# One Z bank and two PB banks in stick-breaking attention, and a later router-logit evacuation

## What was changed

In attention, Z goes from two PSUM buffers to one, and PB from one to two, chosen by the unit's parity. In the router stage, the addition that takes the logits out of PSUM moves from the end of stage c of tile `n-2` to a stage d of its own, issued after the statistics and norm (stage b) of tile `n-1`.

```diff
-        Zb = [ps[:, 0:1024], ps[:, 1024:2048]]
-        PBp = ps[:, 2048:3072]
+        Zs = ps[:, 0:1024]
+        PBs = [ps[:, 1024:2048], ps[:, 2048:3072]]
         Op_ = ps[:, 3072:4096]
...
-                P.add("pe", lambda e, a=a, b=b: e.matmul(Zb[zb][:, a:b], lhsT=NKTp[:, h, kb * 128:(kb + 1) * 128],
+                P.add("pe", lambda e, a=a, b=b: e.matmul(Zs[:, a:b], lhsT=NKTp[:, h, kb * 128:(kb + 1) * 128],
                                                          rhs=QT[:, m, hf * 1024 + a: hf * 1024 + b], start=True, stop=True),
-                      reads=["NKTp", "QT"], writes=[("Z", zb)])
-            P.add("act", lambda e: e.activation(out=Eb[zb][:, c0:], in_=Zb[zb][:, c0:], func=AF.Exp, scale=-1.0),
-                  reads=[("Z", zb)], writes=[("E", zb)])
+                      reads=["NKTp", "QT"], writes=["Z"])
+            P.add("act", lambda e: e.activation(out=Eb[zb][:, c0:], in_=Zs[:, c0:], func=AF.Exp, scale=-1.0),
+                  reads=["Z"], writes=[("E", zb)])
...
-                P.add("pe", lambda e, a=a, b=b: e.matmul(PBp[:, a:b], lhsT=triU, rhs=SPb[zb][:, a:b], start=True, stop=False),
-                      reads=[("SP", zb), "cbf"], writes=["PB"])
+                P.add("pe", lambda e, a=a, b=b: e.matmul(PBs[zb][:, a:b], lhsT=triU, rhs=SPb[zb][:, a:b], start=True, stop=False),
+                      reads=[("SP", zb), "cbf"], writes=[("PB", zb)])
...
-            P.add("act", lambda e: e.activation(out=Ab[zb][:, c0:], in_=PBp[:, c0:], func=AF.Exp, scale=-1.0),
-                  reads=["PB"], writes=[("A", zb)])
+            P.add("act", lambda e: e.activation(out=Ab[zb][:, c0:], in_=PBs[zb][:, c0:], func=AF.Exp, scale=-1.0),
+                  reads=[("PB", zb)], writes=[("A", zb)])
...
+
+        def f_stage_d(i):
             P.add("dve", lambda e: e.tensor_tensor(out=LOG[:, i, :], in0=ps[:, 3072:3108], in1=br_bc, op=ALU.add),
                   reads=["br_bc"], writes=["LOG", "psL"])
...
                 f_stage_c(n - 2)
             if 0 <= n - 1 < NT:
                 f_stage_b(n - 1)
+            if 0 <= n - 2 < NT:
+                f_stage_d(n - 2)
```

More of the change, by code:

```diff
@@ L437, in stage2 @@
             for (a, b) in pieces(c0):
-                P.add("pe", lambda e, a=a, b=b: e.matmul(PBp[:, a:b], lhsT=triU, rhs=SPb[zb][:, a:b], start=True, stop=False),
-                      reads=[("SP", zb), "cbf"], writes=["PB"])
+                P.add("pe", lambda e, a=a, b=b: e.matmul(PBs[zb][:, a:b], lhsT=triU, rhs=SPb[zb][:, a:b], start=True, stop=False),
+                      reads=[("SP", zb), "cbf"], writes=[("PB", zb)])
                 if not first:
-                    P.add("pe", lambda e, a=a, b=b: e.matmul(PBp[:, a:b], lhsT=ones_bf, rhs=Sb[:, a:b], start=False, stop=False),
-                          reads=["S", "cbf"], writes=["PB"])
-                P.add("pe", lambda e, a=a, b=b: e.matmul(PBp[:, a:b], lhsT=NKTp[:, h, kb * 128:(kb + 1) * 128],
+                    P.add("pe", lambda e, a=a, b=b: e.matmul(PBs[zb][:, a:b], lhsT=ones_bf, rhs=Sb[:, a:b], start=False, stop=False),
+                          reads=["S", "cbf"], writes=[("PB", zb)])
+                P.add("pe", lambda e, a=a, b=b: e.matmul(PBs[zb][:, a:b], lhsT=NKTp[:, h, kb * 128:(kb + 1) * 128],
                                                          rhs=QT[:, m, hf * 1024 + a: hf * 1024 + b], start=False, stop=True),
-                      reads=["NKTp", "QT"], writes=["PB"])
+                      reads=["NKTp", "QT"], writes=[("PB", zb)])
             c0b = (c0 // 512) * 512
```

## The computation

```python
# attention, per head, causal: s < t
z = q @ k.T * scale
log_beta = log_sigmoid(z)
log_rem = where(causal, log_sigmoid(-z), 0)
later = cumsum(log_rem, reverse=True) - log_rem
a = where(causal, exp(log_beta + later), 0)
out = a @ v
...
x = layer_norm(ALPHA * x + merged @ w_o)
# router and experts on the normed x
group_probs = softmax(x @ w_rg + b_rg);  expert_logits = x @ w_re + b_re
y = sum over experts e of combine[:, e] * ((silu(x @ w_eg[e]) * (x @ w_eu[e])) @ w_ed[e])
x = layer_norm(ALPHA * x + y + sigmoid(x @ w_pg) * (p @ w_pp))
```

## Baseline

| what | value |
|---|---|
| time, median of 2 runs | 4237.87 us (4224.53 and 4251.22) |
| profiled execution's own time | 4224.61 us |
| its span on the slowest core | 4223.1 us (cores 4201.6 to 4223.1) |
| TensorE matmul busy | 3582.0 us, 85% of the span |
| VectorE busy | 1538.2 us, 36% |
| ScalarE busy | 962.7 us, 23% |
| GpSimd (POOL) busy | 712.4 us, 17% |
| 620 to 670 us, in attention | of 50 us: TensorE 32.62, ScalarE 35.62, POOL 14.80, granted clock 0.87 |
| chain that ended last | line 772 42%, line 788 21%, lines 414, 422 and 449 8% together |

### One profiled run, no edit

The page is one execution under the profiler, slowest core; times in us unless marked ns, Lnnn a source line. Parts: engine busy times, 40 slices in busy tenths (PEclk is TensorE's granted clock), DMA queues, the critical chain, the costliest instruction groups (busy, mean ns, idle before and its releaser), DMA issues.

```text
span 4223.1 us, 48570 instructions; the slowest of 8 cores (4201.6 to 4223.1 us)
## 1 busy us (share of the span) xinstructions
PE 3582.0 (85%) x16288; PEld 1637.2 (39%) x16288; DVE 1538.2 (36%) x2243; ACT 962.7 (23%) x1480; POOL 712.4 (17%) x678
## 2 busy tenths in 40 slices
PE   4676666578665899999999999999999999999950
PEld 3232222233342344444444444444444444444420
DVE  1421111112342244444444444444444444444443
ACT  1257777611331111111111111111111111111112
POOL 2212222132003311111111111111111111111002
PEclk9898898889777999999999999999999999999975
DMA  5000000030212422112212221221222122112001
GB/s 175 0 1 1 1 1 1 22 98 23 75 29 74 152 100 80 60 64 97 80 61 91 79 71 60 100 80 60 67 93 80 60 95 78 67 60 90 1 20 60
DMA packets 127362, 264.93 MB, mean 63 GB/s; under 512 B 5776, under 2 KB 8592, under 8 KB 127120
## 3 DMA queue, kind: packets, MB, share of 16 engines
q1 hardware_dynamic: 127120, 261.84, 18.3%
HBM read 253.43 MB, written 8.39 MB: 62 GB/s over the span
## 4 chain that ended last, share of the span: by engine, by line
PE 75%; ACT 9%; issue 5%; DMA 4%; DVE 3%; POOL 3%; ACTq 0%; POOLq 0%; SPq 0%; DVEq 0%
PE ps L772 42%; PE ps L788 21%; ACT arena L414 3%; PE ps L517 3%; ACT arena L422 2%; ACT arena L449 2%; PE ps L716 1%; PE ps L523 1%; PE ps L311 1%; PE ps L613 1%; DMA out<-arena 1%; POOL arena L840 1%; PE ps L438 1%; DMA arena<-w_in 1%; DMA arena<-x 1%
## 5 line engine op out<-in xcount | busy, mean ns | idle before, releaser
L772 PE MATMUL ps<-arena 128*128 128x512 bf16 x8192 | 1792.4, 379 | 19.3 <-POOL arena L756 19.3
L772 PEld LDWEIGHTS ps<-arena 128*128 128x128 bf16 x8192 | 802.1, 98 | 989.0 <-issue 24.7
L788 PE MATMUL ps<-arena 128*128 128x512 bf16 x4096 | 904.8, 379 | 0.0
L776 DVE TENSOR_TENSOR arena<-ps,arena 128x512 bf16<-128x512 f32 x512 | 353.9, 691 | 1429.7 <-PE ps L772 1405.4
L775 ACT ACTIVATE arena<-ps 128x512 f32<-128x512 f32 x512 | 305.7, 597 | 2332.9 <-PE ps L772 2332.9
L791 DVE SCALAR_TENSOR_TENSOR arena<-ps,arena 128x512 f32<-128x512 f32 x1024 | 767.3, 751 | 124.3 <-PE ps L788 98.2
L756 POOL CAST arena<-arena 128x2048 bf16<-128x2048 f32 x192 | 361.9, 1894 | 2162.0 <-PE ps L772 1478.5
L788 PEld LDWEIGHTS ps<-arena 128*128 128x128 bf16 x4096 | 400.8, 98 | 483.2
L438 PE MATMUL ps<-arena 128*128 128x512 bf16 (+3 forms) x320 | 119.2, 372 | 197.1 <-ACT arena L449 195.2
L455 DVE TENSOR_TENSOR arena<-arena 128x1024 bf16<-128x1024 bf16 (+7 forms) x176 | 91.9, 522 | 470.0 <-PE ps L441 297.7
L449 ACT ACTIVATE arena<-ps 128x128 bf16<-128x128 f32 (+2 forms) x192 | 147.7, 769 | 129.7 <-POOL arena L448 96.4
(11 more groups left out here) (136 smaller groups left out, 1609.1 us busy)
## 6 DMA issues: line engine op xcount, KB each, us to landing
arena<-w_eg SPq DMA_DIRECT2D x64, 1024.0 KB, 6.1
arena<-w_eu SPq DMA_DIRECT2D x64, 1024.0 KB, 6.3
arena<-w_ed SPq DMA_DIRECT2D x64, 1024.0 KB, 7.5
arena<-x SPq DMA_DIRECT2D x32, 512.0 KB, 3.6
arena<-w_in SPq DMA_DIRECT2D x8, 2048.0 KB, 10.7
out<-arena SPq DMA_DIRECT2D x16, 512.0 KB, 2.6
arena<-w_o SPq DMA_DIRECT2D x2, 2048.0 KB, 9.3
arena<-w_pg SPq DMA_DIRECT2D x2, 2048.0 KB, 8.6
```

Of the source, the lines that this page charges most:

```text
L772: P.add("pe", lambda e, k=k, bk=bk, wv=wv, dc=dc, tc=tc: e.matmul(bank(bk), lhsT=wv[:, k, dc * 128:(dc + 1) * 128], rhs=XT[:, k, tc * 512: ...
L776: P.add("dve", lambda e, q=q, hb=hb, dc=dc: e.tensor_tensor(out=hT[hb][:, dc, :], in0=bank(UB[q]), in1=sgx[q], op=ALU.mult), reads=[("ps", ...
L788: P.add("pe", lambda e, dc=dc, bk=bk, ti=ti, hh=hh, hb=hb, wd=wd: e.matmul(bank(bk), lhsT=hT[hb][:, dc, ti * 128:(ti + 1) * 128], rhs=wd[: ...
```

## Timing with the edit

Run time went down by 1.2%.

The changed kernel takes 4178.13 us against 4226.47 us, medians of runs taken side by side: ratio 0.9879, 95% interval 0.9862 to 0.9895, so 48 us less. In the profiled executions of two of the experiments one die ran at a lower clock; their rows are of a core on the other die.

What follows compares the result with a forecast made beforehand. Expert matmuls, 63% of the chain that ended last, stay untouched; ScalarE bounds attention, VectorE then TensorE the router stage. About 18 plus 23 us, sum about 41 us off a 4224 to 4238 us base, gives 4190 us, range 4160 to 4225.

Steps and rivals of the forecast that it cites:

- about 18 us from attention: Attention: of the 21.8 plus 10.0 us of ScalarE waits that ended with a matmul, about 18 us would be removed.
- 23 us from the router stage: Norm and router: 3.2 us a tile of VectorE waiting, limited by TensorE's idle time to 1.4 us, over 16 tiles.
- Full attention units give nothing: Attention, full units: three ScalarE activations run back to back, about 3.0 us per unit, so a second PB bank gains nothing.
- The wait for POOL's memset stays: Attention, diagonal units: 96.4 of 129 us of waiting before the second exponential ends with POOL's memset, which the change leaves.
- Where the PB bank helps: Attention, diagonal units: PB matmuls may start before the preceding exponential ends, removing only waits that ended with a matmul.
- The other 10.0 us: Attention, diagonal units: the second part of the matmul-ended waits before the second exponential, counted as removable beside 21.8 us.
- The single Z bank costs nothing: Attention: Z's matmuls have the logarithm and second exponential, about 2 us, in which to refill the only bank.
- The rival of the prediction: Attention: each exponential of Z waits some 0.5 us for its only bank in 192 units, near 4290 us; chance slower 0.02.
- VectorE's order held the statistics: Router stage: VectorE idled 26.0 us for router matmuls before eight evacuations, 3.2 us a tile, ahead of the statistics.
- TensorE is the second bound: Router stage: TensorE idled only 11.5 us for eight tiles before the transposes, so only 1.4 us a tile returns.

## Looking back

### Why the prediction was right, and which steps of it were off

**The cause of the 48 us.** Two waits were taken away that came from the order of work, in two stages that follow one another: in attention ScalarE's wait for PB's matmuls, 21.8 to 3.7 us, and in the router stage VectorE's wait for the router matmuls, 44.6 us over 15 tiles, which held up the statistics of the next tile. Changed alone, the PB bank made the kernel faster by the ratio 0.9936 and the later evacuation by 0.9931; both give 0.9879. No engine's work became less, and the experts' stage, 2660 us long, did not move.

**The time and its two parts.** Forecast were 4190 us with a range of 4160 to 4225, about 18 us from attention and 23 us from the router stage. Measured were 4178 us, 21.0 us and 26.3 us on one core. Both mechanisms hold, and both terms were some 15% small; that they were so near is in part luck, as the points below on the PB bank and on the 23 us show.

**Full attention units give nothing: right but for the last of a group.** The prediction said that nothing waits for TensorE there. ScalarE's three activations ran back to back before and after, about 3.0 us a unit; the exception, 8 of 64 full units, is told below.

**The wait for POOL's memset stays: right.** It was 96.4 us and is 102.4 us; the growth is waits of 256-wide units that were put down to a matmul before. The memset stands in POOL's queue behind the mask of the next unit, and the PB bank doesn't change that. It is now almost all of what ScalarE waits for before its second exponential.

**Where the PB bank helps: wrong place, near enough in size.** The prediction put the matmul waits into the diagonal units in general and said that a second bank is freedom ScalarE cannot use in a full unit. The larger part, 19.2 us, was one wait of 1.2 us at the end of each of 16 groups, before the exponential of a 1024-wide unit, half of them full units: behind it come only 0.27 and 0.31 us of work of the next group's narrow first unit, too short to cover six PB matmuls. It fell to 4.2 us. The 512-wide units gave another 2.7 us, and these 17.7 us answer to the forecast's 18. The other 10.0 us that the prediction counted as removable, the waits put down to the next Z matmul (L411), did not shrink. With the second bank given to those 16 units alone, their wait fell to 2.1 us and attention got 12.6 us shorter, instead of 23.6 with it given to every other unit: the end of the groups is the largest part, and the rest needs the bank in the diagonal units too.

**The single Z bank costs nothing: right with two PB banks.** ScalarE's waits for Z were 4.2 us before and 2.3 us after, and the 2.3 are the very first unit's. Where most units shared one PB bank beside the one Z bank, they were 6.8 us. The rival of the prediction, that each of 192 exponentials waits some 0.5 us for Z's only bank, did not come.

**VectorE's order held the statistics: right.** VectorE works its list in order, so the four small operations of the statistics stood behind an addition that waited for the router matmuls. Before, it waited 44.6 us there over 15 tiles; after, only at the last tile, behind which no statistics stand. The Trainium skill (PSUM — Partial Sum Buffer, section Engine vs sequencer instructions) says that the queues of ScalarE, VectorE and GpSimd are strictly first in, first out. The trace agrees: in one turn before, the addition started at 1114.69 us after 2.48 us of idle time and the statistics at 1114.81, though the row sum that the first of them reads was done a turn earlier, at 1097.6, and the sum of squares that the third reads at 1112.3.

**TensorE is the second bound: right, and shown.** With the evacuation put into the middle of the statistics VectorE waited 33.8 us for the router again, 30 us more than with the evacuation behind the norm, and the stage was only 6.4 us longer. Only the wait that reaches the transposes counts.

**The 23 us of the router stage: right sum, wrong terms.** The prediction took TensorE's 11.5 us of idle time before eight tiles' transposes, called all of it gain, and scaled it to 16 tiles. But 5.1 of the 11.5 us were the first tile's, where the stagger is still filling, and they stayed. Over the stage that idle time was 27.9 us, and 10.5 us of it remain: 5.0 at the first tile, and 5.4 in the last two turns, which have no output projection to hide the norm. 17.4 us were gained there: 6.4 in those last two turns (5.89 and 5.94 us of idle time became 3.54 and 1.89), 11.0 in the others. The other 8.2 us were not in the prediction at all: the router matmuls became shorter, 44.3 to 36.1 us. So 23 us came out near the measured 26.3 because a gain that was not foreseen made up for one that was put too high.

That is the clock. In one turn before, the granted clock over most of the router matmuls was 0.55 and they took 3.25 us for the tile, in the next 0.87 and 2.22 us; in two turns after it was 1.00 and they took 1.95 us. Full speed is the 2.4 GHz level; the lower values are stretches partly at 1.2 GHz. What differs ahead of them: before, TensorE stood idle for 1.1 and 0.5 us ahead of the transposes of these two turns and 2.2 us behind them; after, it went from the output projection into the transposes without a gap and stood idle only behind them, 2.1 to 2.3 us. The other turns before go the same way (core 3, without the first tile and the last two): where the transposes had waited up to 0.35 us the router matmuls took 1.95 us (5 tiles), after waits of 0.74 to 0.98 us 2.1 to 3.1 us (5 tiles), after 1.2 to 2.5 us 3.6 us (3 tiles). With the evacuation deferred alone the router matmuls took 36.6 us, with attention changed alone 45.4 us, so it belongs to the deferral. The Trainium skill (TensorE: Matmul & The Clock Gate, Part 1) says that the lower clock is the default and that activity releases it. The rows agree in direction. That the lower clock makes the router matmuls longer is in the rows; no run changed the idle time ahead of them by itself, so that this idle time brings the clock down is argued and not shown.

### What to carry to other kernels

Look for the gain of a second buffer where the size of the work changes, a wide step followed by a narrow one, and not in the steady state, which may have no wait at all. On an engine that works in order, put an operation that waits for another engine behind the independent work that follows it; how much that brings is read from the engine that is the next bound, here 17 us of TensorE's idle time and 8 us of its shorter matmuls, and not VectorE's 45 us of waiting. A wait of 2 us a turn that stays inside that slack costs little: 30 us of it, put back, made the stage 6.4 us longer.

### What the runs showed that was not expected

With the order of VectorE's work TensorE's clock changed: without any change to them, the router matmuls of the stage took 36.1 us instead of 44.3. And giving PB's second bank to the units with the longest wait only, 16 of 192, removed that wait (19.2 to 2.1 us) but let the waits for Z before 768-wide units grow from 1.9 to 4.3 us, and kept 12.6 us of 23.6.
